# Recurrence of a chunked RWKV layer: one copy on another engine, one product group and one mask group moved in the order of work

### What does this kernel compute?

```python
def rwkv7_time_mix(h, ...):
    r, k, v = xr @ wr, xk @ wk, xv @ wv
    w_log = -softplus(-(w0 + tanh(xw @ w1) @ w2)) - 0.5      # low-rank product 1
    a = sigmoid(a0 + (xa @ a1) @ a2)                         # low-rank product 2
    kk = normalised heads of k * k_k
    k = k * (1.0 + (a - 1.0) * k_a)
    decay = exp(-exp(w_log))
    y = wkv7_scan(r, decay, k, v, -kk, kk * a)
    ...

def wkv7_scan(r, decay, k, v, a_vec, b_vec):
    # S_t = S_{t-1} diag(w_t) + (S_{t-1} a_t) b_t^T + v_t k_t^T ;  y_t = S_t r_t
    def step(S, inp):
        r_t, w_t, k_t, v_t, a_t, b_t = inp
        sa = einsum('bhvk,bhk->bhv', S, a_t)
        S = S * w_t[:, :, None, :] + sa[..., :, None] * b_t[..., None, :] + v_t[..., :, None] * k_t[..., None, :]
        return S, einsum('bhvk,bhk->bhv', S, r_t)
```

### What was edited?

There are four edits. TensorE's vectors generator loses its leading empty piece. The copy of KT from its bank goes from VectorE to ScalarE, behind the copy of BT. VectorE's first two inverse pieces, which each did one head (G1, G2, then W), become one piece that does G1 and W of both heads and one that does G2 of both. `window` now takes the first piece of the inverse before the first piece of the vectors, where three stages run together. Nothing else in the VectorE and ScalarE generators of the vectors is moved.

```diff
     def pe_w_vectors(self, pe, w, p):
         o = w.sets[p % 2]
-        yield
         pe.wait_ge(self.wkv_wa_in, p)
...
-        self.free[2], self.free[3] = (self.A, "w BT", p), (self.V, "w KT", p)
+        self.free[2], self.free[3] = (self.A, "w BT", p), (self.A, "w KT", p)
...
     def act_w_vectors(self, a, w, p):
...
         a.activation(o["BT"], self.bank[2][:], ACT.Copy).then_inc(*self.A.up("w BT", p))
+        a.activation(o["KT"], self.bank[3][:], ACT.Copy).then_inc(*self.A.up("w KT", p))
         yield
...
     def dve_w_vectors(self, v, w, p):
...
-        v.wait_ge(self.T, "w bt", p)
-        v.tensor_copy(o["KT"], self.bank[3][:]).then_inc(*self.V.up("w KT", p))
         yield
...
     def pe_w_inverse(self, pe, w, p):
...
-        pe.wait_ge(self.A, "w BT", p)
-        pe.wait_ge(self.V, "w KT", p)
+        pe.wait_ge(self.A, "w KT", p)
...
     def dve_w_inverse(self, v, w, p):
...
-            for g, b, key in (("G1", 4 + h, "w g1"), ("G2", 6 + h, "w g2")):
-                v.tensor_tensor(hd[g].rearrange("p t a s -> p t (a s)"), quarters(self.bank[b][:]), spread(w.both), ALU.mult).then_inc(
-                    *self.V.up(key, p, h))
+            v.tensor_tensor(hd["G1"].rearrange("p t a s -> p t (a s)"), quarters(self.bank[4 + h][:]), spread(w.both), ALU.mult).then_inc(
+                *self.V.up("w g1", p, h))
             v.wait_ge(self.V)
             v.tensor_tensor(hd["W"], hd["G1"][:, :, 0, :], spread(w.up[0]), ALU.mult).then_inc(*self.V.up())
             v.wait_ge(self.V)
             v.tensor_tensor(hd["W"], hd["W"], spread(w.stack), ALU.add).then_inc(*self.V.up("w w", p, h, 0))
-            yield
+        yield
+        for h, hd in enumerate(w.heads):
+            v.tensor_tensor(hd["G2"].rearrange("p t a s -> p t (a s)"), quarters(self.bank[6 + h][:]), spread(w.both), ALU.mult).then_inc(
+                *self.V.up("w g2", p, h))
+        yield
...
 def window(*stages):
     runs = [[g, 0, n] for g, n in stages]
     if len(stages) == 3:
-        next(stages[-1][0])
+        next(stages[1][0])
+        runs[1][1] += 1
+        next(stages[2][0])
     while runs:
```

### What does the profiler show before the change?

The page is one execution under the profiler, slowest core; times in us unless marked ns, Lnnn a source line. Parts: engine busy times, 40 slices in busy tenths (PEclk is TensorE's granted clock), DMA queues, the critical chain, the costliest instruction groups (busy, mean ns, idle before and its releaser), DMA issues.

```text
span 3384.7 us, 45906 instructions
## 1 busy us (share of the span) xinstructions
PE 3063.1 (90%) x19574; PEld 2499.1 (74%) x19577; DVE 2033.0 (60%) x3132; ACT 1105.0 (33%) x1685; POOL 91.1 (3%) x101
## 2 busy tenths in 40 slices
PE   6998899998988998986988778799999998799999
PEld 5876787886766787873757777678887787678887
DVE  5856895876576885866436777644444254545353
ACT  2334332223263431322324333242123343442121
POOL 0000000000000000000001211000000001100000
PEclk8998999998998998997988888799999997999999
DMA  8751454544512444540310000222332220023232
GB/s 238 176 181 43 159 181 149 177 161 150 180 47 82 167 131 163 185 143 14 108 24 8 11 12 7 73 86 95 100 100 76 88 99 13 7 75 97 91 99 87
DMA packets 236401, 345.56 MB, mean 102 GB/s; under 512 B 19605, under 2 KB 121949, under 8 KB 236197
## 3 DMA queue, kind: packets, MB, share of 16 engines
q1 hardware_dynamic: 217780, 327.27, 30.1%
q10 hardware_dynamic: 18416, 15.36, 1.7%
HBM read 340.45 MB, written 2.15 MB: 101 GB/s over the span
## 4 chain that ended last, share of the span: by engine, by line
PE 69%; DVE 19%; ACT 5%; DMA 5%; issue 1%; SPq 0%; DVEq 0%; ACTq 0%
PE bank L141 67%; DVE w_tiles L150 3%; DVE w_low L150 3%; DVE ada_acc L162 2%; PE bank L144 2%; ACT w_high L147 1%; ACT stage L147 1%; DMA weight_ring<-in_f_w_down 1%; DMA first_ada<-in_w_ada 1%; DVE x_natural L150 1%; DVE u_low L150 1%; DMA weight_ring<-in_f_w_up 1%; DMA weight_ring<-in_d_w_in 1%; DVE x_natural L162 1%; DVE stage L150 1%
## 5 line engine op out<-in xcount | busy, mean ns | idle before, releaser
L150 DVE TENSOR_TENSOR w_low<-weight_ring,w_high 128x2048 fp32r<-128x2048 f32 (+2 forms) x212 | 463.9, 2189 | 609.2 <-ACT w_high L147 609.2
L147 ACT ACTIVATE w_high<-weight_ring 128x2048 fp32r<-128x2048 f32 (+2 forms) x212 | 388.1, 1831 | 767.6 <-DMA weight_ring<-in_mlp_down 171.3
L141 PE MATMUL bank<-u_high,w_high 128*128 128x512 f32 x1472 | 583.7, 397 | 14.4 <-DVE w_low L150 5.4
L141 PE MATMUL bank<-u_low,w_high 128*128 128x512 f32 x1472 | 576.7, 392 | 0.0
L141 PE MATMUL bank<-u_high,w_low 128*128 128x512 f32 x1472 | 576.5, 392 | 0.0
L141 PE MATMUL bank<-w_high,u_high 128*128 128x512 f32 x896 | 354.8, 396 | 11.4 <-DVE u_low L150 6.5
L141 PE MATMUL bank<-w_low,u_high 128*128 128x512 f32 x896 | 351.0, 392 | 0.0
L141 PE MATMUL bank<-w_high,u_low 128*128 128x512 f32 x896 | 350.9, 392 | 0.0
L141 PEld LDWEIGHTS bank<-u_high,w_high 128*128 128x128 f32 x1472 | 278.7, 189 | 84.6 <-DVE u_low L150 17.0
L141 PEld LDWEIGHTS bank<-u_high,w_low 128*128 128x128 f32 x1472 | 278.5, 189 | 59.4
L141 PEld LDWEIGHTS bank<-u_low,w_high 128*128 128x128 f32 x1472 | 278.8, 189 | 56.3
(11 more groups left out here) (388 smaller groups left out, 4337.4 us busy)
## 6 DMA issues: line engine op xcount, KB each, us to landing
ada_ring<-in_mod_w SPq DMA_DIRECT2D x48, 1024.0 KB, 7.4
weight_ring<-in_f_w_up SPq DMA_DIRECT2D x44, 1024.0 KB, 5.1
ada_ring<-in_w_ada SPq DMA_DIRECT2D x40, 1024.0 KB, 7.3
weight_ring<-in_mlp_up SPq DMA_DIRECT2D x32, 1024.0 KB, 5.4
weight_ring<-in_mlp_down SPq DMA_DIRECT2D x32, 1024.0 KB, 5.0
weight_ring<-in_f_w_down SPq DMA_DIRECT2D x24, 768.0 KB, 4.7
weight_ring<-in_m_w_in SPq DMA_DIRECT2D x16, 1024.0 KB, 9.9
weight_ring<-in_d_w_in SPq DMA_DIRECT2D x12, 1024.0 KB, 5.2
```

The source lines that it names most:

```text
L141: return self.e.matmul(out, l, r, start=start, stop=stop, skip_group_check=True)
L147: return self.e.activation(out, in_, f, **kw) if self.live else QUIET
L150: return self.e.tensor_tensor(out, a, b, op) if self.live else QUIET
```

### How fast was the old version?

| | |
|---|---|
| time, median of 3 runs (lowest, highest) | 3405.2 us (3399.24, 3406.45) |
| the profiled execution's own time | 3386.05 us |
| its span | 3384.7 us |
| TensorE busy in the span | 3063.1 us (90%) |
| VectorE busy in the span | 2033.0 us (60%) |
| ScalarE busy in the span | 1105.0 us (33%) |
| stretch 1815 to 2115 us, inside the recurrence: TensorE, VectorE, ScalarE, GpSimd busy | 242.92, 223.06, 108.75, 53.75 us of 300 |
| granted TensorE clock in that stretch | 0.84 |

### What was predicted before the run?

The order of work across TensorE, VectorE and ScalarE was taken to set each window; 2 us gained against 6 to 8 lost gave 24 to 36 us over six windows, shaded to 26: 3431 us, range 3388 to 3450.

### Faster or slower?

Change in run time: +2.2%.

The changed kernel takes 3475.36 us (median of 4 runs, 3471.64 to 3484.85); the kernel before took 3402.22 us beside it (3393.35 to 3406.45). The ratio is 1.0223, with a 95% interval of 1.0192 to 1.0254: 73 us slower. The forecast was slower by 26 us.

A forecast was written before the change was run, and what follows sets the result against it.

The forecast's parts named there:

- three groups now wait for their producers: TensorE's chunk products and both transposes in each window: waiting for VectorE's operations, some 6 us that formerly ran beside TensorE's next level.
- The cumulative sums gain 2 us a window: TensorE's vectors: sums done early while the inverse's first level starts no sooner than before, 2 us gained per window.
- The second head's factor comes 1.3 us sooner: Start of the inverse on VectorE: second mask products of both heads put behind, second head's factor 1.3 us sooner.
- KT's copy costs ScalarE 0.6 us on the chain: KT's copy leaves VectorE (0.69 us) and lands on ScalarE just ahead of copies on the chain, about 0.6 us.
- The way to a faster kernel: Inputs ready in every slot, low-rank products' 3.8 us stay gained: 3 us net in seven windows, 3384 us; faster: chance 0.25.
- The final shading down: Whole-kernel sum: loss shaded down to 26 us, since VectorE's own waits shrink.

### Why was the prediction right in the direction and wrong in the size?

**The main cause.** The removed empty piece brings not only the low-rank products forward but everything TensorE does for the next pair's vectors, while the VectorE and ScalarE pieces that feed it stay. By the program TensorE goes through its pieces in order (the vectors of a pair count as 8 pieces in a window, the inverse as 33 and the states as 16, so each later group came an eighth of a window sooner), and it stands still in front of products whose input is not made yet, with the next level of the inverse ready behind them. With this shift alone on the kernel before the time was 3484.43 us (ratio 1.0231), and with the shift alone undone it was 3395.25 us (0.9998). In six windows of the recurrence TensorE's idle time grew from 59.7 to 105.5 us; 38.6 us of the growth are the two groups of transposes, which wait for VectorE. By the Trainium skill, PSUM — Partial Sum Buffer, section Engine vs sequencer instructions, matmuls start and complete in program order. The trace agrees: in one window TensorE stood idle for 3.16 us, then ran the first transposes, and the matmuls of the inverse's level, ready after 1.7 us, began only behind them, 5.1 us after it had gone idle.

**Slower, because three groups now wait for their producers.** This mechanism was forecast and holds. Its size is the step that failed. The forecast put these waits at some 6 us a window; in one window of the changed kernel they measured 2.65 us before the chunk products, 3.11 before the first transposes and 4.91 before the second, 10.7 us, of which 1.5 was there before: 9.1 us added. It had counted only VectorE's own pieces of the vectors, as 2 us for the chunk products' input (three operations of 0.68), 1.4 and 2.7 for the transposes'. But VectorE's pieces stand in an order too, and in the same places it first does the additions to T and W that the inverse's level has just released, 2.00 us for four of them, and ahead of the second transposes' input six of them (2.66 us) and a reduction of 0.69 us for the states. The wait runs from TensorE's last matmul to the end of all that.

**The clock, which the forecast left out.** With the low-rank products forward and everything else in its old place TensorE's clock in the windows is 0.91, its work takes 235.2 us and it idles for 56.2. In the changed kernel the clock is 0.81, the work takes 263.0 us, the idle time is 105.5. Of these 77 us of difference in six windows 49 are idle time and 28 slower work. So the fair price of the early sums, chunk products and transposes is 12.9 us a window, a third of it by the clock. Against the kernel before only 11.9 us of slower work is visible, because the low-rank products, moved alone, give 19.7 us of faster work. With 36 matrix products a window put into the waits, few enough to end inside them, the time fell from a ratio of 1.0223 to 1.0143 and the clock rose from 0.81 to 0.95, with the order of the real work and the length of the waits unchanged. The clock is an effect of the waits that adds to them: filled, the kernel still has 1.4% of its 2.2% loss. The Trainium skill, TensorE: Matmul & The Clock Gate, section HAM oscillation — how this bites in real kernels, tells of waits for a DMA that send TensorE back to its half rate, so that the work behind them starts slow. The trace agrees in kind, with waits for VectorE: after 4.91 us of standing still the eight transposes took 1.58 us at a granted clock of 0.62, against 1.06 us at 1.00 in the kernel with filled waits. First the changed kernel, then the filled one:

```profile
1953.24 1.58 PE L144 MATMUL bank<-core_constants,w_tiles 128*128 128x128 f32 x8 [4.91 <-DVE w_art L165]
```

```profile
1924.88 1.06 PE L144 MATMUL bank<-core_constants,w_tiles 128*128 128x128 f32 x8 [0.91 <-DVE w_art L165]
```

**The cumulative sums gain 2 us a window.** Wrong. They were to be done by the time at which the inverse's first level used to start. In the window looked at that level started 12.9 us behind G instead of 11.4, since G itself took 3.5 instead of 2.03 us and the sums 3.11 instead of 1.99, at a granted clock of 0.54 and 0.62 instead of 1.00. In six windows the sums took 17.9 instead of 11.9 us and TensorE waited 3.4 us for their input, where it had not waited before.

**The second head's factor comes 1.3 us sooner.** Right for the wait that it was to shorten, but it gave no time. With the masks in their new order and TensorE's work in its old one the first inverse products waited 7.5 instead of 14.6 us in six windows, 1.2 us each. The products of the states waited 15.1 instead of 8.8 us in the same windows, which the forecast did not count: VectorE's addition for them stands behind all four masks in either order. The time was that of the kernel before (ratio 0.9998, 0.9977 to 1.0019). In the kernel with all edits the first wait fell to 2.7 us; there the low-rank products fill a part of it.

**KT's copy costs ScalarE 0.6 us on the chain.** With that copy alone TensorE waited 5.0 instead of 2.1 us for ScalarE at one group of products in six windows, 0.5 us a window, but the time (ratio 1.0012, 0.9997 to 1.0027) does not clear zero. At any rate it is small.

**The way to a faster kernel.** The prediction named one, to 3384 us: every engine finds its inputs ready, and the 3.8 us of low-rank products, moved into the time of the masks, stay gained. This gain exists: 3375.39 us (ratio 0.9931) was measured with these products behind G and the pieces behind them back in their places. But it is largely another one than was named: of the 25.8 us by which its six windows are shorter than with everything in the old place, 19.7 are the same work at a higher clock (0.91 instead of 0.84), and the 3.8 us of low-rank products had themselves been measured at a granted clock of 0.50. The change as made could not show the gain, since the same edit moved the later pieces too.

**The sum.** Forecast were 24 to 36 us for the six full windows and 26 us in all; measured were 57.7 for the six, 13.7 for the second window and 73 in all. The final shading down, on the ground that VectorE's own waits shrink, went the wrong way: VectorE idles 145.4 instead of 79.1 us in six windows, up to 5.59 us at a time.

### What carries over to other kernels?

Where engines run hand-placed pieces in order, taking out an empty piece moves everything behind it. To move one group, take the slack out in front of it and put it in again behind it: here that single empty piece is the difference between 2.2% slower and 0.7% faster. As here, a consumer's piece is best put one slot behind its producer's. When a wait is priced, add up all that the producer's queue holds between the last thing it is given and the thing waited for, not just the operations that make the input, and then ask what the standing engine's clock does afterwards.

### What did the runs show of the hardware that was not expected?

More work on TensorE made the kernel faster: 36 matrix products more in a window, whose results nobody reads, took 6.0 us off it (the changed kernel with them against the changed kernel). The windows ran at a granted clock of 0.95 instead of 0.81.

The clock also differs from one execution of the same program to the next, and the time with it. Among 19 executions of the kernel before on one chip the fastest took 3382.1 us at a mean granted clock of 0.939 and the slowest 3408.61 us at 0.928. The first window is the most exposed: from its first low-rank product to the first G took 38.8 us in the trace of the kernel before and 52.6 us in the trace with KT's copy alone, whose TensorE order is the same. Most of the latter ran at 0.54:

```profile
1740.00:1786.00 46.00, 37.42 (x60) 12.86 (x60) 11.31 (x19) 11.81 (x20) 0.00 (x0) 0.54 0.12 16
```

The changed kernel's trace has 52.5 us there, at 0.61. That looks like another 14 us of loss, and makes its span 85.6 us longer instead of 73. Whether the change has a part in it is open: the four traces with all of TensorE's work for the vectors forward have 52.5 to 54.8 us there, the three in the old order 38.8, 40.0 and 52.6, so the long form comes without the change too, though the short one never showed with it.
